# The second block's scan and its attention phase, written as one order of work per engine

### What is the reference?

```python
pa, pb, pc, pd = _split(h @ w_in[l], GROUP_COLS)
ya = _rwkv7_mixer(pa, ...)            # the scan: state = state*w + (state @ -kk) b^T + v k^T, 4 heads of 64
yb = _diff_attn_mixer(pb, ...)        # "df": softmax(q1 k1) - lam * softmax(q2 k2), times v
yc = _spatial_gating_mixer(pc, ...)   # "sg": gelu, layer norm, 128x128 token mixing, gate
yd = _forgetting_attn_mixer(pd, ...)  # "fx": causal attention with a decay added to the scores
y = jnp.concatenate([ya, yb, yc, yd], axis=-1)
x = x + g1 * (y @ w_out[l])
h = _rms_norm(x, norm2_g[l]) * (1.0 + sc2) + sh2
x = x + g2 * _conv_glu_ffn(h, ...)
```

### What does the change do?

The separate mix functions are gone; their work stands inside `rw_pe`, `rw_act`, `rw_dve` and `rw_pool`, written out unit by unit among the scan's steps. Each piece has its PSUM banks in the table `SCAN`. The statistics of the gating mixer move ahead of the scan, into the last projection. The score rows share the memory of `raw0`, `w_hi0` and `raw2`, and the queue that loads weights waits for the last units' transposes before the second chunk of `wo`. The order of the df units, the order in which `wo` takes its eight inputs, and the places of several scan tiles change too.

```diff
@@ LayerTokens: at the end of the last projection
+        mc.need(act, "sg.stat")
+        act.activation(self.block.bn[:, :, 0:1], self.block.bn[:, :, 7:8], ACT.Sqrt, bias=mc.eps)...
...
+        mc.need(dve, "sg.gelu")
+        for n in range(NT):
+            dve.bn_stats(bn[:, n, 0:6], v[:, n, 256:512]).then_inc(*m.mark("dve", "vector"))
...
@@ SecondBlock.__init__
-        self.rows = [at(f"rows{i}", [P, 2, 2, T], base + 2 + 4 * i) for i in range(3)]
-        self.probs = [mc.alias(f"probs{i}_2", [P, 2, T], F32, mc.places[n]) for i, n in enumerate(("w_lo1", "tmp4"))]
-        self.OF = at("fx_out", [P, 2, T], 4)
-        self.OA = mc.alias("products_and_factors", [P, 2, 2 * P], F32, mc.places["tmp7"])
-        self.DO = at("df_out", [P, 2, T], base + 14)
+        homes = [mc.places[n] for n in ("raw0", "w_hi0", "raw2")]
+        self.rows = [mc.alias(f"rows{i}", [P, 2, 2, w], F32, homes[i]) for i, w in enumerate((T, 3 * P, 2 * P))]
+        self.fx_rows = [mc.alias(f"fx_rows{i}", [P, 2, T], F32, homes[i]) for i in range(3)]
+        self.probs = [mc.alias("probs0_2", [P, 2, T], F32, mc.places["w_lo1"]), at("probs1_2", [P, 2, T], 4)]
+        self.OF = at("fx_out", [P, 2, T], 7)
+        self.MX = at("mixed", [P, 2, T], 9)
+        self.OA = mc.alias("products_and_factors", [P, 2, 2 * P], F32, mc.places["w_hi0"] + 3 * T * 4)
+        self.DO = at("df_out", [P, 2, T], base + 2)
+        self.units = [("df", n // 4, t) for n, t in enumerate((0, 2, 1, 3, 2, 1, 3, 0))] + [
+            ("fx", p, t) for p in range(2) for t in (range(NT) if p == 0 else reversed(range(NT)))]
@@ sp_all
-                mc.sp_stream(sp, self.s_o, ins, l)
+                mc.sp_stream(sp, self.s_o, ins, l, each=lambda j: mc.need(sp, "mx.t14.0", "mx.t14.1", "mx.t15.0", "mx.t15.1") if j == 1 else None)
@@ rw_pe, a part of the written order (the other three engines have the like)
+        need("rw.TTr1")
+        scores(0)
+        need("rw.T30.1", "rw.T30.0")
+        turned("TT0", self.TM[:, 0, :])
+        need("rw.U01.0")
+        to_pairs("mg01", H(self.TT, 1), H(self.U, 1))
...
+        need("rw.Qr0.0", "rw.PTr0.1")
+        step(1, 0)
+        need("rw.Rr0.1")
+        readout(1, 0)
+        step(3, 1)
...
+        need("rw.S61")
+        step(6, 1)
+        need("rw.S40")
+        step(4, 0)
+        readout(4, 0)
+        readout(6, 1)
+        need("mx.pt2.1")
+        scores(4)
...
+        turned_rows(15, 0)
+        turned_rows(14, 1)
+        turned_rows(15, 1)
+        spread(3)
+        need("mx.pt15.1")
+        spread(2)
+        need("mx.y0")
+        values(15)
+        values(14)
@@ pe_all
             self.rw_pe(pe)
-            self.mix_pe(pe)
-            mixed = [f"mx.{n}lo{k}" for n in "ydsx" for k in range(2)]
+            mixed = ("mx.ylo0", "mx.ylo1", "mx.dlo0", "mx.dlo1", "mx.slo0", "mx.slo1", "mx.xlo0", "mx.xlo14")
+            mc.need(pe, "mx.oa15")
...
-                            tiles=None if j else lambda k: mixed[k], order=(4, 5, 6, 0, 1, 2, 3, 7))
+                            tiles=None if j else lambda k: mixed[k], order=(4, 5, 6, 0, 3, 2, 7, 1))
```

More of the change, by code:

```diff
@@ L932, in dve @@
             self.block.v_prep_dve(dve, j)
+        mc.need(dve, "sg.gelu")
+        bn = self.block.bn
+        for n in range(NT):
+            dve.bn_stats(bn[:, n, 0:6], v[:, n, 256:512]).then_inc(*m.mark("dve", "vector"))
+        dve.wait_ge(*m.mine("dve"))
+        for n in range(NT):
+            dve.bn_aggr(bn[:, n, 6:8], bn[:, n, 0:6]).then_inc(*m.mark("dve", "sg.stat"))
         mc.chunk_ready(dve, s, 0, 5, layer)
@@ L1695, in rw_pe, with scores @@
         by_head = lambda a, c: mc.ident[halves[a], halves[a]]
-        need("l.pc.out0", "l.pc.out1", "rw.kp0", "rw.bc0")
+        pj, U = self.pj, self.units
+        def scores(n):
+            kind, p, t = U[n]
+            q, wd = slice(t * P, t * P + P), (t + 1) * P
+            out = lambda r: bank(f"S{n}", r)[:, 0:wd]
+            if kind == "df":
+                for r in range(4):
+                    a = slice(32 * r, 32 * r + 32)
+                    x = mm(out(r), pj[a, 9 + p, q], pj[a, 7 + p, 0:wd])
+            else:
+                for par in range(2):
+                    mm(out(par), pj[halves[par], 13 + p, q], pj[halves[par], 11 + p, 0:wd], stop=False)
+                for par in range(2):
+                    x = mm(out(par), self.pick[0:8, 2 * p + par, :], self.FR[0:8, 0:wd], start=False)
+            x.then_inc(*m.mark("pe", f"mx.S{n}"))
@@ new lines, in turned_rows, with values @@
+        def turned_rows(n, par):
+            rows = self.rows[n % 3][:, par, 0, :] if U[n][0] == "df" else self.fx_rows[n % 3][:, par, :]
+            for i in range(U[n][2] + 1):
+                x = pe.transpose(bank(f"t{n}.{par}")[:, i * P:i * P + P], rows[:, i * P:i * P + P], mc.ident[:, :])
+            x.then_inc(*m.mark("pe", f"mx.t{n}.{par}"))
+        def values(n):
+            kind, p, t = U[n]
+            col = (0 if kind == "df" else 512) + p * P
+            out = bank(f"v{n}")
+            for ch in range(t + 1):
+                for par in range(2):
+                    mm(out[halves[par], 0:P], self.v3[:, ch, col + par * HD:col + par * HD + HD],
+                       self.probs[n % 2][:, par, ch * P:ch * P + P], start=ch == 0, stop=ch == t)
+            for par in range(2):
+                f = mc.lows[:, 8 + n % 4 * 2 + par:9 + n % 4 * 2 + par] if kind == "df" else mc.inv[:, n % 4 * 4 + par:n % 4 * 4 + par + 1]
+                x = mm(out[halves[par], P:2 * P], f.to_broadcast([P, HD]), mc.ident[:, :])
+            x.then_inc(*m.mark("pe", f"mx.v{n}"))
@@ new lines, in gated, with mean, variances @@
+        def gated(k):
+            for n in range(NT):
+                for par in range(2):
+                    g = 2 * k + par
+                    x = mm(bank(f"mix{k}")[halves[par], n * P:n * P + P], self.v3[:, n, 256 + g * HD:320 + g * HD], self.sgw[:, g, :])
+            x.then_inc(*m.mark("pe", f"mx.mix{k}"))
+        def mean(k):
+            mm(bank(f"mean{k}")[:, :], self.b64, self.Y[:, k, :]).then_inc(*m.mark("pe", f"mx.mean{k}"))
+        def variances():
+            for i, k in enumerate((2, 3, 0, 1)):
+                heads = self.sh["head_window"][:, 6 - 2 * i:38 - 2 * i]
+                for q in range(NT):
+                    x = mm(bank("var")[32 * q:32 * q + 32, 0:P], heads, by_time(mc.tmp[k], q), start=i == 0, stop=i == 3)
+            x.then_inc(*m.mark("pe", "mx.var"))
@@ L1698, in rw_pe, with spread @@
+        def spread(i):
+            for q in range(NT):
+                for par in range(2):
+                    row = mc.ident[:, 32 * q + 2 * i + par:32 * q + 2 * i + par + 1].to_broadcast([P, HD])
+                    x = mm(by_time(bank(f"x{i}")[halves[par], :], q), row, mc.tmp[6][:, 0:P])
+            x.then_inc(*m.mark("pe", f"mx.x{i}"))
+        need("l.pc.out0", "rw.kw1")
+        turned("tr_k1", self.kw[:, 1, :])
+        need("l.pc.out1", "l.pc.out2", "rw.kp0", "rw.bc0")
         to_pairs("A0", H(self.KK, 0), H(self.A, 0))
-        need("l.pc.out2", "l.pc.out3", "rw.rt0")
@@ L1776, in rw_pe @@
+        need("mx.z1.2")
         to_heads("OT10", (K(self.O64, 0), K(self.TM, 0)))
+        need("mx.w0.1")
+        turned_rows(0, 1)
         need("rw.TT4r0")
[L1778 to L1781, removed]
+        scores(2)
+        need("mx.w0.0")
+        turned_rows(0, 0)
+        need("rw.U10.0")
         in_place("mg10", H(self.U, 0), H(self.TT, 0))
-        need("rw.bmv0.0")
@@ new lines, in rw_pe @@
+        scores(5)
+        need("mx.z4.3", "mx.f3")
+        values(3)
+        need("mx.yc1")
+        mean(0)
+        need("mx.z5.2", "mx.oa2")
+        scores(6)
+        need("mx.w4.0")
+        turned_rows(4, 0)
+        need("mx.w4.1", "mx.oa3")
+        turned_rows(4, 1)
+        need("mx.z5.3", "mx.pt4.0")
+        scores(7)
+        need("mx.z6.3")
+        gated(0)
+        need("mx.z6.0")
+        gated(1)
+        need("mx.pt4.1")
+        values(4)
+        need("mx.w5.1")
+        turned_rows(5, 1)
@@ new lines, in rw_pe @@
+        need("mx.w5.0")
+        turned_rows(5, 0)
+        need("fxp.n0", "fxp.n1", "fxp.n2", "fxp.n3", "mx.oa4", "mx.z7.0")
+        scores(8)
+        need("mx.w6.0")
+        turned_rows(6, 0)
+        need("mx.w6.1")
+        turned_rows(6, 1)
+        need("mx.pt5.0", "mx.f5")
+        values(5)
+        need("mx.z8.0", "mx.pt6.0")
+        scores(9)
+        need("mx.oa5", "mx.w7.0")
+        turned_rows(7, 0)
+        turned_rows(7, 1)
+        need("mx.f6")
+        values(6)
+        need("mx.z9.0")
@@ new lines, in rw_pe @@
+        scores(10)
+        need("mx.mixed1")
+        turned_rows(8, 1)
+        need("mx.oa6")
+        turned_rows(8, 0)
+        need("mx.mixed0", "mx.f7")
+        values(7)
+        scores(11)
+        need("mx.oa7")
+        turned_rows(9, 1)
+        need("mx.pt8.1")
+        turned_rows(9, 0)
+        values(8)
+        scores(12)
+        need("mx.oa8")
+        variances()
```

(328 more changed lines are left out.)

899 lines of the change are left out of this document (442 added, 457 removed), and 23 rows, old and new, of the table SCAN.

### What did one profiled run look like?

One profiled execution on the slowest core, in us unless ns is written; L12 is line 12 of the kernel. 1 busy time (PEld: TensorE's weight loads), 2 busy tenths in 40 slices (PEclk: granted clock), 3 DMA queues, 4 the chain that ended last, 5 costly groups with the idle time before them and its releaser, 6 DMA issues.

```text
span 2624.6 us, 37562 instructions
## 1 busy us (share of the span) xinstructions
PE 2528.7 (96%) x15408; PEld 2037.2 (78%) x15408; DVE 1100.8 (42%) x1767; ACT 1037.7 (40%) x1654; POOL 1075.0 (41%) x582
## 2 busy tenths in 40 slices
PE   8999999999998999997998899999999989999999
PEld 6888877788886788885767678888877767788887
DVE  4666131314333566504385634442036664344410
ACT  4223142516333322224444744443245365544421
POOL 3444444343444444443433234444433323344443
PEclk9999999999999999998999899999999999999999
DMA  5555433130332455522220023333332201233332
GB/s 193 193 193 190 145 130 128 61 101 27 97 102 86 161 192 193 179 97 95 88 80 20 1 73 98 98 97 96 100 117 85 65 4 33 81 97 96 95 97 90
DMA packets 78298, 273.80 MB, mean 104 GB/s; under 512 B 8752, under 2 KB 9520, under 8 KB 78000
## 3 DMA queue, kind: packets, MB, share of 16 engines
q1 hardware_dynamic: 78128, 271.40, 31.5%
HBM read 269.27 MB, written 2.10 MB: 103 GB/s over the span
## 4 chain that ended last, share of the span: by engine, by line
PE 92%; DVE 4%; ACT 3%; issue 1%; POOL 0%; DMA 0%; SPq 0%; DVEq 0%; ACTq 0%; POOLq 0%
PE bank L245 25%; PE bank L246 25%; PE bank L247 25%; PE bank L2142 3%; PE bank L1655 2%; PE bank L892 1%; PE bank L894 1%; PE bank L893 1%; PE bank L2165 1%; PE bank L560 1%; PE bank L1511 1%; PE bank L794 1%; PE bank L547 1%; PE bank L531 1%; PE bank L796 1%
## 5 line engine op out<-in xcount | busy, mean ns | idle before, releaser
L229 POOL TENSOR_TENSOR w_lo<-raw,w_hi 128x1024 fp32r<-128x1024 f32 (+2 forms) x406 | 946.6, 2332 | 1295.5 <-PE bank L247 1014.6
L245 PE MATMUL bank<-h_hi,w_hi 128*128 128x512 f32 x2112 | 838.9, 397 | 33.7 <-DVE h_lo L382 16.3
L246 PE MATMUL bank<-h_lo,w_hi 128*128 128x512 f32 x2112 | 828.7, 392 | 0.0
L247 PE MATMUL bank<-h_hi,w_lo 128*128 128x512 f32 x2112 | 828.1, 392 | 0.0
L220 ACT ACTIVATE w_hi<-raw 128x1024 fp32r<-128x1024 f32 x408 | 426.5, 1052 | 531.1 <-PE bank L247 433.9
L245 PEld LDWEIGHTS bank<-h_hi,w_hi 128*128 128x128 f32 x2112 | 399.6, 189 | 140.8 <-issue 44.8
L247 PEld LDWEIGHTS bank<-h_hi,w_lo 128*128 128x128 f32 x2112 | 400.4, 190 | 84.3
L246 PEld LDWEIGHTS bank<-h_lo,w_hi 128*128 128x128 f32 x2112 | 400.9, 190 | 80.1 <-issue 0.5
L247 PE MATMUL bank<-hidden_hi,w_lo 128*128 128x512 f32 x704 | 274.0, 389 | 0.0
L245 PE MATMUL bank<-hidden_hi,w_hi 128*128 128x512 f32 x704 | 274.0, 389 | 0.0
L246 PE MATMUL bank<-hidden_lo,w_hi 128*128 128x512 f32 x704 | 274.0, 389 | 0.0
(11 more groups left out here) (419 smaller groups left out, 2738.4 us busy)
## 6 DMA issues: line engine op xcount, KB each, us to landing
ada<-in_ada SPq DMA_DIRECT2D x96, 512.0 KB, 3.6
raw<-in_ff_up SPq DMA_DIRECT2D x88, 512.0 KB, 5.9
raw<-in_l.ff_up SPq DMA_DIRECT2D x88, 512.0 KB, 3.5
raw<-in_l_fm SPq DMA_DIRECT2D x36, 512.0 KB, 3.5
raw<-in_ff_down SPq DMA_DIRECT2D x32, 512.0 KB, 4.4
raw<-in_l.ff_down SPq DMA_DIRECT2D x32, 512.0 KB, 3.5
raw<-in_l_wo SPq DMA_DIRECT2D x16, 512.0 KB, 3.6
raw<-in_ff_down SPq DMA_DIRECT2D x16, 384.0 KB, 3.0
```

The source lines that it names most:

```text
L229: pool.tensor_tensor(self.wlo[lo][:, 0:kt * P], self.raw[slot][:, 0:kt * P], self.whi[slot][:, 0:kt * P].bitcast(F32), ALU.subtract).then_ ...
L245: pe.matmul(bank[:, :], wh[:, b], hi[:, k, :], start=first, stop=False)
L246: pe.matmul(bank[:, :], wh[:, b], lo[:, k, :], start=False, stop=False)
L247: return pe.matmul(bank[:, :], wl[:, b], hi[:, k, :], start=False, stop=last)
```

### What were the times without the change?

| | before |
|---|---|
| time, median of 3 | 2625.88 us |
| the profiled execution | 2626.37 us, span 2624.6 us |
| mean granted TensorE clock | 0.981 |
| PE busy | 2528.7 us (96%) |
| DVE, ACT, POOL busy | 1100.8, 1037.7, 1075.0 us |
| chain that ended last | PE 92%, DVE 4%, ACT 3%, issue 1% |
| DMA, mean | 104 GB/s |

### What was expected?

The prediction took TensorE to bound the whole program but latency the changed stretch. Gains of 10, 4 and 3 us (17 a layer) less 2 for late weights made 15, 30 in all: 2596 us, range 2574 to 2620.

### Faster or slower?

Run time went down by 1.2%.

The changed kernel takes 2594.16 us (median of 4 runs, 2592.31 to 2598.65), the kernel before 2624.96 us in the same set; the ratio is 0.9884, 95% interval 0.9866 to 0.9901. The forecast of 2596 us and its range held.

The account below looks back on a forecast made before the run.

Parts of the forecast that it names:

- Latency, not TensorE, bounds the stretch.: Projection's last copy to output projection's first matmul, 116.5 us a layer: bound by latency, though TensorE bounds the whole program.
- Twice the chain leaves TensorE for long, 8.1 and 6.1 us.: Chain off TensorE at scan's end with first softmax (8.1 us) and at deviations, exponentials and copies (6.1 us).
- 10 us a layer from work moved into these holes, 3 from the scan's short waits.: Some 10 of 14.2 us off TensorE would go; attention filling the scan's short waits would give 3 us.
- 4 us a layer back from the clock.: In the windows from 1450 and 1490, 4 of the 7.1 us lost to a lower granted clock would return.
- 2 us a layer lost to the late weights.: Output projection's second chunk, fetched after the last units' transposes: most of 7 us hidden, a 2 us wait left.
- each engine stands behind waits that come later than the order assumes: Attention work on ScalarE and VectorE delays the scan, weights add 7 us: layer 5 us longer, 2636 us; slower 0.08.

Follow-up runs that it names:

- the fillers: Kernel before with two extra 128x512 products in the tail's 3.07 us hole and seven small 128x128 products around the first transposes, results unused: 2621.1 us, ratio 0.9982.

### Why was the prediction right, and in which parts it was not?

The main cause of the 30.8 us: in each of the two layers the stretch from scan to output projection lost 14.5 to 14.8 us, and more than half of that (40.2 to 31.6 us in the first layer, 8.5 us, some 0.6 of it work that the new order does earlier) fell in the attention's last eight units and its finish, which overlap with no scan work at all. Most of it came from the order of the pieces on each engine. With the overlap alone undone this tail still took 31.6 us; with two pieces of VectorE's and ScalarE's work moved in the old loop and nothing else changed it took 34.8 us, and the program 2618.36 us (ratio 0.9969, 0.996 to 0.9979). The rest, 5.9 and 6.5 us a layer, fell in the part with the scan: 76.4 to 70.5 us in the first layer. There this order needs the overlap: with none of it it took 89.3 us, with two attention units in the scan 82.1. By the windows, attention work moved into a scan where VectorE had time to spare: before, VectorE was busy for 26 of the scan's 47 us and for 25.9 of the 29.1 us behind it; after, the scan was 9.5 us longer and the rest of that part 15.4 us shorter.

- **"Latency, not TensorE, bounds the stretch."** Held: the same matmuls are done in 12% less time. But little of it shows as idle time of TensorE: of the 14.5 us gained in the first layer 3.5 were idle (13.2 us before, 9.7 after), and 10.9 are matmul time that the profile counts as busy. The clock explains some 4.6 of those. Part of the rest is waiting that the profile counts as busy, and how much is not measured: four score products took 3.06 us before and 2.95 with the full clock restored by extra products, since VectorE freed their banks one by one, while four of the same shape took 1.14 in the changed kernel.
- **"Twice the chain leaves TensorE for long, 8.1 and 6.1 us."** The chain does; TensorE does so for 3.07 us of the second and in no gap over 0.64 us of the first. In the first it was busy for 6.29 of 8.06 us by the profile, with matmuls off the chain, and seven extra products of 0.93 us put there made the program slower (2636.54 us, ratio 1.0034, 1.0022 to 1.0046, some 4.5 of their 6.5 us a layer) in place of vanishing in a hole. The step that failed is reading a piece of chain on another engine as idle time of TensorE; the timeline of TensorE itself decides that.
- **"10 us a layer from work moved into these holes, 3 from the scan's short waits."** The sum of 13 stood for what proved to be some 10 (14.5 less the clock's 4.6), and it was put in the wrong place. TensorE's idle time in the part with the scan did not fall (7.7 us before, 8.6 after). The tail gave 8.5 us, 3.2 of them through the clock, by a mechanism that the prediction did not name: a square root between exponentials costs ScalarE two table loads of 1.28 us, it stood behind a copy for which ScalarE waited 2.04 us, VectorE stood 3.74 us in line for its result, and the copies that TensorE needed stood behind both.
- **"4 us a layer back from the clock."** Near. Two products in the 3.07 us hole kept the clock up in the tail and shortened it by 3.2 us (40.16 to 36.93). In the first part the low clock was cheap: with its 10.2 us at 1.2 GHz gone in one layer, that part was 0.7 us shorter with the fillers' own 0.7 us in it. Together about 4.6 us in the traces, an estimate. In the medians the two extra products in that hole gave the whole program 3.5 us, under 2 a layer.
- **"2 us a layer lost to the late weights."** It did not come. From the output projection's first matmul to the next norm the first layer takes 43.73 us before and 43.96 after, and the only wait in it besides the one that was there is 0.3 us for ScalarE. The load and the split of the second chunk hide under the first chunk.
- **The rival, "each engine stands behind waits that come later than the order assumes".** It did not happen here, but it is real: the same pieces in the same order with the overlap alone taken out took 2636.68 us, ratio to the kernel before 1.0036 (1.0022 to 1.005), more than the loop that they replaced.

The total came out at 14.5 a layer for a forecast of 15 since the misplaced terms balanced, and that closeness is luck: less from holes in the scan's part, none lost to the weights, and a tail that the forecast had not seen as a place of its own.

What stays open: whether the part with the scan could get its 6 us without the overlap, since the only order tried without it was laid out for it; that time to spare on VectorE is what pays them is read from the windows, and no run changed VectorE's work alone. The new banks, and the order in which the output projection takes its inputs, were not tried alone either. Nor were the moved gating statistics; in the changed kernel VectorE's four normalisations (2.5 us) stand on the chain ahead of the scan's first mask.

### What carries over to other kernels?

Before a large overlap is built, cut the stretch at points that both orders pass and look in each part for an engine that stands in line for a slow piece with ready work behind it: two moves got 5 of 14.5 us a layer here in the trace, 4 to 4.5 in the medians. A chain that leaves the busiest engine is not a hole in that engine, and an engine that the profile calls busy may be waiting inside a row of short matmuls; check its own timeline, compare the same row where nothing holds it, and price the low clock only where that engine sets the pace. An order written for an overlap is tuned to it: without the overlap it can be slower than a plain loop.

### What did the runs show that was not expected?

- The granted clock fell to 0.50 at 1450.9 in the kernel before, though TensorE's idle gaps in the 9 us ahead of it were 0.64 us at most and some 1.7 us together as the profile shows them. It stayed there for 10.2 us with TensorE shown busy throughout. Shorter waits hide inside these figures: the four score products at 1446.43 took 1.50 us at a clock of 1.00, four of the same shape 0.93 in the changed kernel.
- Those 10.2 us at half clock cost about 1.4 us by estimate, the tail's 6.8 us cost 3.2. A busy share of 10 of 10 in both does not tell them apart; in the first, four score products took 3.06 us at half clock and 2.95 at the full one.
- A 128x512 product in fp32 took 0.93 us at the full clock, as two instructions, against 0.23 us between the starts of the fp32r products of the same size in the output projection.
